# Paired heads in two softmax loops, one activation table set in the stick attention, norms by half rows

### What does this kernel compute?

```python
# ab, head h: one masked softmax over 256 keys; log counts stand in the bias
o = softmax(q @ k.T * hd**-0.5 + bias) @ v
# nsa, head h of group g: three branches, gated
o = g0 * (p_cmp @ v_cmp) + g1 * (softmax(q @ ks.T + bias) @ vs) + g2 * (softmax(q @ kw.T + bias) @ vw)
# stick, head h
z = q @ k.T * hd**-0.5                 # strictly causal
a = exp(z - sum_{later keys} softplus(z))
o = a @ v
def _rms(x, g): return x / sqrt(mean(x*x) + 1e-6) * g
```

### What was edited?

Three parts. (1) The softmax loop of "ab" and "nsa" goes by pairs of jobs, two heads on rows 0 to 63 and 64 to 127; in "nsa" both jobs of a pair are of the same branch. Score matmuls, and the matmuls that weigh V (on columns 0 to 63 and 64 to 127), alternate between the two heads; scratch buffers go from 4 to 6; VectorE scales two jobs behind instead of one; the pipeline is three steps of two jobs deep instead of five of one. The stick attention's score and weighing matmuls alternate too. (2) The stick loop's Abs, Exp, Ln and Copy run under one table set, loaded once ahead of the loop, and each norm starts with an Sqrt on a spare element. (3) The RMS norms' squares and scalings go by halves of 512 columns, each waiting for its own half of the source; TensorE's transposes wait for their own half.

```diff
+        def root_table_act(act, name):
+            act.wait_ge(*vec_done["spare"])
+            act.wait_ge(*act_done.last())
+            act.activation(spare[:, 1:2], spare[:, 0:1], ACT.Sqrt).then_inc(*act_done.up((name, "table")))
         def layer_norm_act(act, name):
+            root_table_act(act, name)
...
         def rms_act(act, name, src):
+            root_table_act(act, name)
             for tt in range(NT):
-                for event in src[tt]:
-                    act.wait_ge(*event)
-                act.activation(R[:, tt, :], X[:, tt, :], ACT.Square, accum_out=ss[:, tt:tt + 1])...
+                for h in range(2):
+                    for event in src[tt][h]:
+                        act.wait_ge(*event)
+                    sl = slice(h * 512, h * 512 + 512)
+                    act.activation(R[:, tt, sl], X[:, tt, sl], ACT.Square, accum_out=nst[:, tt, h:h + 1])...
...
         def rms_dve(dve, name):
             for tt in range(NT):
                 dve.wait_ge(*act_done[name, "squares", tt])
-                dve.tensor_scalar(nrs[:, tt:tt + 1], ss[:, tt:tt + 1], 1.0 / D, RMS_EPS, ALU.mult, ALU.add)...
+                dve.tensor_scalar(nrs[:, tt:tt + 1], nst[:, tt, 0:1], nst[:, tt, 1:2], D * RMS_EPS, ALU.add, ALU.add)...
+            for tt in range(NT):
                 dve.wait_ge(*act_done[name, "root", tt])
                 dve.reciprocal(nrs[:, tt:tt + 1], nrs[:, tt:tt + 1])...
-                dve.scalar_tensor_tensor(R[:, tt, :], X[:, tt, :], nrs[:, tt:tt + 1], GB[:, 0, :], ALU.mult, ALU.mult)...
+                for h in range(2):
+                    sl = slice(h * 512, h * 512 + 512)
+                    dve.scalar_tensor_tensor(R[:, tt, sl], X[:, tt, sl], nrs[:, tt:tt + 1], GB[:, 0, sl], ALU.mult, ALU.mult)...
...
         # stick, scores (weigh the same way)
                 for h in range(2):
                     pe.matmul(ps[b][:, 0:S], kT[r, p, 0:P], qT[r, p, :], start=True, stop=True)
+                for h in range(2):
+                    b, r = 2 * (p % 2) + h, slice(HD * h, HD * h + HD)
                     pe.matmul(ps[b][:, S:384], kT[r, p, P:S], qT[r, p, P:S], start=True, stop=True)...
...
+            act.preload_act_table_set("natural_log_exp_and_others")
             for n in range(8 + 4):
...
         # Softmax.pe
-                for n in range(self.n_jobs + 5):
-                    if n >= 5: ... weigh(pe, m, self.pT[m % 4])
-                    if 3 <= n < self.n_jobs + 3: ... three transposes of job n - 3
-                    if n < self.n_jobs: ... two score matmuls of job n
+                for s_ in range(self.n_pairs + 3):
+                    if s_ < self.n_pairs:
+                        for n in (2 * s_, 2 * s_ + 1): ... waits
+                        for n in (2 * s_, 2 * s_ + 1):
+                            pe.matmul(ps[n % 4][:, S:384], self.q(n)[:, 0:P], self.k(n)[:, 0:P], start=True, stop=True)
+                        for n in (2 * s_, 2 * s_ + 1):
+                            pe.matmul(ps[n % 4][:, 0:S], self.q(n)[:, P:S], self.k(n), start=True, stop=True)...
+                    if 2 <= s_ < self.n_pairs + 2: ... three transposes of each of jobs 2s-4, 2s-3
+                    if s_ >= 3: ... weigh(pe, s_ - 3, (self.pT[n % 4], self.pT[(n + 1) % 4]))
...
         # Softmax.dve, job n
-                        if n >= 1:
-                            inverse(n - 1)
+                        if n >= 2:
+                            inverse(n - 2)
...
         # nsa: rows of a job, and the branch
-            return slice(HD * (n // 2 % 2), HD * (n // 2 % 2) + HD)
+            return slice(HD * (n % 2), HD * (n % 2) + HD)
-            i, par, br = n // 4, n // 2 % 2, n % 2
+            i, par, br = n // 4, n % 2, n // 2 % 2
...
         # nsa weigh
+                    for r, g, _ in heads:
+                        pe.matmul(o[r, 0:S], vcr[q, g, :], pcT[q, g, :], start=True, stop=False)
+                for r, g, pT_ in heads:
+                    pe.matmul(o[r, 0:S], vv[:, 0, g * HD:g * HD + HD], pT_[:, 0:S], start=False, stop=False)
+                for r, g, pT_ in heads:
+                    m = pe.matmul(o[r, P:S], vv[:, 1, g * HD:g * HD + HD], pT_[:, S:384], start=False, stop=(br == 1))
```

More of the change, by code:

```diff
@@ L468, in transposed_pe @@
             for tt in range(NT):
-                for event in ready[tt]:
-                    pe.wait_ge(*event)
                 for h in range(2):
+                    for event in ready[tt][h]:
+                        pe.wait_ge(*event)
                     b = 2 * tt + h
@@ L567, in rms_act @@
         def rms_act(act, name, src):
-            ss = nst[:, 0, 0:NT]
+            root_table_act(act, name)
             for tt in range(NT):
-                for event in src[tt]:
-                    act.wait_ge(*event)
-                act.activation(R[:, tt, :], X[:, tt, :], ACT.Square, accum_out=ss[:, tt:tt + 1]).then_inc(*act_done.up((name, "squares", tt)))
+                for h in range(2):
+                    for event in src[tt][h]:
+                        act.wait_ge(*event)
+                    sl = slice(h * 512, h * 512 + 512)
+                    act.activation(R[:, tt, sl], X[:, tt, sl], ACT.Square, accum_out=nst[:, tt, h:h + 1]).then_inc(*act_done.up((name, "squares", tt)))
             for tt in range(NT):
                 act.wait_ge(*vec_done[name, "mean", tt])
-                act.activation(nrs[:, tt:tt + 1], nrs[:, tt:tt + 1], ACT.Sqrt).then_inc(*act_done.up((name, "root", tt)))
+                act.activation(nrs[:, tt:tt + 1], nrs[:, tt:tt + 1], ACT.Sqrt, scale=1.0 / D).then_inc(*act_done.up((name, "root", tt)))
         def rms_dve(dve, name):
-            ss = nst[:, 0, 0:NT]
             for tt in range(NT):
                 dve.wait_ge(*act_done[name, "squares", tt])
-                dve.tensor_scalar(nrs[:, tt:tt + 1], ss[:, tt:tt + 1], 1.0 / D, RMS_EPS, ALU.mult, ALU.add).then_inc(*vec_done.up((name, "mean", tt)))
+                dve.tensor_scalar(nrs[:, tt:tt + 1], nst[:, tt, 0:1], nst[:, tt, 1:2], D * RMS_EPS, ALU.add, ALU.add).then_inc(*vec_done.up((name, "mean", tt)))
+            for tt in range(NT):
                 dve.wait_ge(*act_done[name, "root", tt])
@@ L586, in rms_dve @@
                     dve.wait_ge(*rows_in[name, "rows"])
-                dve.scalar_tensor_tensor(R[:, tt, :], X[:, tt, :], nrs[:, tt:tt + 1], GB[:, 0, :], ALU.mult, ALU.mult).then_inc(
-                    *vec_done.up((name, "x", tt), (name, "all")))
+                for h in range(2):
+                    sl = slice(h * 512, h * 512 + 512)
+                    dve.scalar_tensor_tensor(R[:, tt, sl], X[:, tt, sl], nrs[:, tt:tt + 1], GB[:, 0, sl], ALU.mult, ALU.mult).then_inc(
+                        *vec_done.up((name, "x", tt, h), (name, "x", tt), (name, "all")))
         def stage_begins(e, own, name):
@@ L639, in conv_pe @@
         def conv_pe(pe):
-            transposed_pe(pe, "conv", X, [[x_in["x"], ident_in["ident"]], []])
+            transposed_pe(pe, "conv", X, [[[x_in["x"], ident_in["ident"]], []], [[], []]])
             stage_begins(pe, mm_done, "conv")
@@ L1324, in stick_pe @@
         def stick_pe(pe):
-            transposed_pe(pe, "stick", X, [[vec_done["ln stick", "x", tt]] for tt in range(NT)])
+            transposed_pe(pe, "stick", X, [[[vec_done["ln stick", "x", tt]], []] for tt in range(NT)])
             stage_begins(pe, mm_done, "stick")
@@ L1370, in weigh @@
                     pe.matmul(ps[b][r, 0:S], V[:, 0, hh_ * HD:hh_ * HD + HD], zb[u][:, h, 0:S], start=True, stop=False)
+                for h in range(2):
+                    hh_, r = 2 * p + h, slice(HD * h, HD * h + HD)
                     m = pe.matmul(ps[b][r, P:S], V[:, 1, hh_ * HD:hh_ * HD + HD], zb[u][:, h, S:384], start=False, stop=True)
@@ L1522, in bass_two_blocks_kernel, with __init__ @@
         class Softmax:
-            def __init__(self, name, n_jobs, q, k, bias, scr, pT, stats, gate, ready, biased, free):
-                self.name, self.n_jobs, self.q, self.k, self.bias = name, n_jobs, q, k, bias
+            def __init__(self, name, n_pairs, q, k, bias, scr, pT, stats, gate, ready, biased, free):
+                self.name, self.n_pairs, self.q, self.k, self.bias = name, n_pairs, q, k, bias
                 self.scr, self.pT, self.stats, self.gate = scr, pT, stats, gate
@@ L1563, in dve @@
-            def dve(self, dve, weighed):
+                for s_ in range(self.n_pairs + 3):
+                    if s_ < self.n_pairs:
+                        for n in (2 * s_, 2 * s_ + 1):
+                            for event in self.ready(n):
+                                pe.wait_ge(*event)
+                            if n >= 4:
+                                pe.wait_ge(*vec_done[name, "biased", n - 4])
+                            else:
+                                for event in self.free(n % 4):
+                                    pe.wait_ge(*event)
+                        for n in (2 * s_, 2 * s_ + 1):
```

(154 more changed lines are left out.)

11 lines of the change are left out of this document (4 added, 7 removed).

### What does the profiler show before the change?

How to read it: one execution, slowest core, us unless ns; L and a number is a source line. 1 busy time by engine, 2 the same in 40 slices (tenths; PEclk the granted TensorE clock), 3 DMA queues, 4 the chain that set the end, 5 groups by cost and what they waited for, 6 DMA issues and landing times.

```text
span 2305.8 us, 34883 instructions
## 1 busy us (share of the span) xinstructions
PE 1834.4 (80%) x14842; PEld 1271.6 (55%) x14842; DVE 815.3 (35%) x1624; ACT 658.3 (29%) x1165; POOL 36.0 (2%) x62
## 2 busy tenths in 40 slices
PE   7868677677668568776667759989996879989997
PEld 7754333333358354333333338579985775569995
DVE  5852111010144342101011046545555454445554
ACT  4321000000034721000000025444444433334443
POOL 0000000000000000000000000100000000000000
PEclk9879888887879789889888869589997975579998
DMA  7429999999964038999999964335554421025550
GB/s 266 147 91 377 418 419 419 419 419 419 418 235 146 1 146 351 418 419 418 419 419 419 418 235 173 72 120 192 191 183 109 168 80 21 16 100 184 183 183 23
DMA packets 85122, 568.03 MB, mean 246 GB/s; under 512 B 9675, under 2 KB 14027, under 8 KB 18363
## 3 DMA queue, kind: packets, MB, share of 16 engines
q1 hardware_dynamic: 79888, 549.63, 60.3%
q0 software_dynamic: 4400, 14.55, 2.6%
q10 hardware_dynamic: 668, 1.49, 0.2%
HBM read 564.54 MB, written 1.10 MB: 245 GB/s over the span
## 4 chain that ended last, share of the span: by engine, by line
PE 52%; DMA 34%; DVE 6%; ACT 5%; issue 2%; POOL 0%; ACTq 0%; SPq 0%; DVEq 0%; POOLq 0%
DMA ring<-in_expert_w_down 17%; DMA ring<-in_expert_w_up 11%; PE ps L408 11%; PE ps L429 5%; PE ps L430 5%; PE ps L431 5%; PE ps L452 5%; PE ps L894 5%; DMA arena<-in_expert_w_down 4%; PE ps L1561 2%; PE ps L1862 1%; PE ps L1560 1%; PE ps L474 1%; PE ps L901 1%; PE ps L878 1%
## 5 line engine op out<-in xcount | busy, mean ns | idle before, releaser
L363 DVE TENSOR_TENSOR wlo<-ring,whi 128x1024 fp32r<-128x1024 f32 x272 | 331.0, 1225 | 336.3 <-ACT whi L357 336.3
L894 PE MATMUL ps<-ring,arena 128*32 128x256 f32 x4096 | 306.3, 425 | 167.0 <-DMA ring<-in_expert_w_up 99.9
L357 ACT ACTIVATE whi<-ring 128x1024 fp32r<-128x1024 f32 x272 | 286.2, 1058 | 384.6 <-PE ps L431 204.5
L429 PE MATMUL ps<-XHL,wlo 128*128 128x256 f32 x1024 | 295.9, 289 | 21.9 <-DVE arena L1929 7.6
L894 PEld LDWEIGHTS ps<-ring,arena 128*32 128x32 f32 x4096 | 125.6, 119 | 319.9 <-DMA ring<-in_expert_w_up 142.9
L430 PE MATMUL ps<-XHL,whi 128*128 128x256 f32 x1024 | 294.0, 287 | 0.0
L431 PE MATMUL ps<-XHL,whi 128*128 128x256 f32 x1024 | 293.7, 287 | 0.0
L429 PEld LDWEIGHTS ps<-XHL,wlo 128*128 128x128 f32 x1024 | 201.0, 196 | 25.4 <-issue 14.6
L1248 DVE COPY arena<-ps 128x256 f32<-128x256 f32 x64 | 27.2, 425 | 513.2 <-PE ps L894 513.2
L430 PEld LDWEIGHTS ps<-XHL,whi 128*128 128x128 f32 x1024 | 201.1, 196 | 0.8
L431 PEld LDWEIGHTS ps<-XHL,whi 128*128 128x128 f32 x1024 | 200.9, 196 | 0.0
(11 more groups left out here) (319 smaller groups left out, 2183.3 us busy)
## 6 DMA issues: line engine op xcount, KB each, us to landing
ring<-in_expert_w_up SPq DMA_DIRECT2D x192, 1024.0 KB, 20.6
ring<-in_expert_w_down SPq DMA_DIRECT2D x64, 1024.0 KB, 21.3
arena<-in_expert_w_up SPq DMA_DIRECT2D x44, 1024.0 KB, 20.4
arena<-in_expert_w_down SPq DMA_DIRECT2D x42, 1024.0 KB, 21.3
R<-in_expert_w_down SPq DMA_DIRECT2D x22, 1024.0 KB, 21.3
ring<-in_w_ffn_gate SPq DMA_DIRECT2D x22, 1024.0 KB, 4.8
ring<-in_w_ffn_up SPq DMA_DIRECT2D x22, 1024.0 KB, 4.8
ring<-in_w_ffn_down SPq DMA_DIRECT2D x22, 1024.0 KB, 4.9
```

What stands on the lines that cost most here:

```text
L357: act.activation(hi, src, ACT.Copy).then_inc(*w_hi.up(k))
L363: dve.tensor_tensor(lo, src, hi.bitcast(F32), ALU.subtract).then_inc(*w_lo.up(k))
L429: pe.matmul(o, wl[:, c, cs_], XH[:, x, :], start=(x == 0), stop=False)
L894: m = pe.matmul(dst[WIN * j:WIN * j + WIN, :], x, w[:, 256 * j:256 * j + 256], start=first, stop=last)
```

### How long did it take before?

| what | value |
|---|---|
| time, median of 3 | 2304.45 us |
| the profiled execution's own time | 2307.58 us |
| its span | 2305.8 us |
| TensorE busy, whole span | 1834.4 us (80%) |
| VectorE busy | 815.3 us (35%) |
| ScalarE busy | 658.3 us (29%) |
| "nsa" softmax, 1890 to 2022 us: TensorE, VectorE, ScalarE busy | 128.11, 58.59, 45.67 us; granted clock 0.50 |
| "ab" softmax, 1480 to 1490 us: TensorE, VectorE, ScalarE busy | 10.00, 5.21, 3.64 us; granted clock 0.50 |
| stick loop, 780 to 790 us: TensorE, VectorE, ScalarE busy | 7.67, 3.15, 8.42 us; granted clock 0.68 |

### Did it help?

New time over old: 0.9428, so faster.

The kernel after takes 2171.68 us (median of 4, 2170.2 to 2178.46) against 2305.01 us, 133 us less: ratio 0.9428, 95% interval 0.9407 to 0.9449. The profiled execution took 2170.39 us, with a span of 2168.6 us. The forecast was 2209 us, between 2178 and 2240.

A forecast was written before the change was run, and what follows sets the result against it. TensorE was taken to bound both softmax loops at clock 0.50. Savings of 43 (nsa), 17 (ab), 13 (stick) and 18 us (norms) sum to 91, plus a few from the clock: 2209 us, between 2178 and 2240.

The forecast's parts named there:

- TensorE was the bound of both softmax loops before: Softmax loops: TensorE busy 128 of 132 us in nsa and all of the time in ab, at granted clock 0.50.
- A pair of jobs goes from 8.8 us to about 6: Softmax loops: overlap takes 40 to 45% off paired matmuls; 43 us over 16 nsa pairs, 17 us over 8 ab pairs.
- May also lift the clock; I count a few us: Softmax loops: fuller array use may lift the granted clock, giving up to 20 us more, of which a few were counted.
- Records stay in order, so two heads overlap only where neighbours alternate: Softmax loops' matmuls: two heads overlap only between alternating neighbours, each weight load costing its turn; 40 to 45% off.
- VectorE's floor: Softmax loops: a pair falls to about 6 us, near VectorE's own 3.7 us busy plus its gaps.
- Norms and tables, 31 us: Stick loop's table loads 13 us; five RMS norms at 3 us and four layer norms at about 1 us, together 18 us.
- The way to a slower kernel, no overlap and a pipeline too deep: Softmax loops: weight loads serialise, VectorE and TensorE wait in turn, 2 us a pair; about 2312 us; chance slower 0.015.

### Why the forecast missed its range

The measured gain is 133 us; the forecast said 96. The direction was right. Two terms were too small: what the overlap takes off TensorE, and what the clock adds.

- **TensorE was the bound of both softmax loops before: right.** It was busy 126.5 of 131.7 us in the nsa loop, at half clock. Why the clock was at half, although TensorE hardly paused, I hadn't asked. Using all rows and columns of the array, with as many matmuls in the same order and nothing overlapping, raised it from 0.50 to 0.92 in that loop and took 91 us off the kernel.
- **"A pair of jobs goes from 8.8 us to about 6": the step that failed.** It took 40 to 45% off the paired matmuls, on the ground that each weight load still costs its turn, and left the clock as it was. Measured, the second head's records start 7 ns behind the first head's, weight loads too, so it comes almost for nothing: the paired matmuls lose half. With pairing at the low clock (half of the rows left out) a pair took 5.1 us, and that kernel 2190.64 us, 83.7 us less than the 2274.31 us of the one with the norms and tables alone. I had 60 us there.
- **"May also lift the clock; I count a few us": mis-sized.** I had the effect and counted some 4 us of at most 20. With the full rows the clock in the nsa loop is 0.91 instead of 0.50, a pair takes 4.0 us, and the kernel 2171.68 us instead of 2190.64: 19 us, nearly all of that bound. Overlap and clock together are the 102.6 us. Alone, the clock brought the nsa loop from 131.7 to 71.0 us and the overlap to 73.6 us, with TensorE still busy 65.8 and 69.7 us of it; both bring it to 61.6 us. The two gains don't add up, since with both TensorE is busy 45.9 us only and VectorE ends the loop.
- **"Records stay in order, so two heads overlap only where neighbours alternate": too strict.** With each head's matmuls issued together the kernel took 2175.71 us. Where a head had two matmuls in a row the heads still ran together, though the second head's first stands behind the first head's second in the program; where it had three they ran one after the other, and TensorE's busy time in the nsa loop rose from 45.9 to 56.7 us.
- **VectorE's floor: right in kind.** I read 3.7 us busy a pair. It now sets 3.42 us a pair in nsa (1.71 us a job); 0.22 us more work on it added 0.14 us to each such job, while 0.29 us more on ScalarE added none to three jobs of four. What lifts the mean to 4.0 us a pair is a wait of some 1.1 us in every fourth job for ScalarE's output copy. The Trainium skill, TensorEngine Tiling (Array Packing), section PSUM Bottleneck, says that tiling speeds up TensorE but not the evacuation of PSUM. This trace agrees: VectorE's bias additions, which read the scores from PSUM, took 557 ns each before and take 549 ns after, and they are the largest share, a quarter, of the nsa loop's chain of waits now.
- **Norms and tables, 31 us: right in sum (31.0 us measured with these parts alone), by luck in part.** The terms were 13 us for the stick loop, five times 3 us for RMS norms and four times 1 us for layer norms; the last two make 19 us, where I wrote 18, and the kernel has six RMS norms, not five. The stick loop had 17 table loads, not the 14 that I counted, and one stands ahead of it now; the stage gave 17.5 us of the 20.5 us of sixteen loads, where I had 13. The ab, ffn0, ple0 and nsa stages, each with one RMS norm, gave 3.9 to 4.7 us each, of which 2.3 us is TensorE's shorter idle time; the ffn1 stage, which has one too, gave nothing (200.0 and 200.3 us). Three layer norms gave nothing: their Sqrt table was off the chain already, and TensorE waits 7.50, 6.82 and 7.15 us there after as it did before.
- **The way to a slower kernel, no overlap and a pipeline too deep: didn't happen.** Both heads' records run together from 7 ns on.

The main cause of the result, then: two 64-row heads now stand next to each other in TensorE's queue. They run at the same time (busy time in the nsa loop 126.5 to 69.7 us at the same clock) and with their full rows the granted clock goes from 0.50 to 0.91 (busy time to 45.9 us); TensorE falls under VectorE, and both softmax loops together shrink from 182.7 to 88.6 us.

Left open: how much of the last step, from 71.0 us with the old loop at the high clock to 61.6 us, comes from the deeper pipeline and six scratch buffers and how much from TensorE's lighter load. That was not tried. The paired kernel at the low clock, the one with the whole array and the one with the heads in turn were run once each. The 4.8 us less in the moe1 stage don't seem to be the change's: with heads issued in turn, otherwise the same kernel, that stage took 521.3 us against 522.3 before.

### What carries over to other kernels?

Look at the granted clock of a stretch before costing a change to its matmuls. A TensorE that is always busy at 0.50 with 64-row matmuls may have two factors to gain, overlap and clock; here each alone took about half off its busy time (126.5 to 69.7 and to 65.8 us), and both brought it to 45.9 us. The floor is the next engine's pace per job, read from its own chain and not from its mean busy share, and past that floor the two don't add up. Put independent small matmuls that lie on different rows or columns next to each other, and alternate them where each has more than two in a row. And look whether a table load is on the chain before crediting its removal.

### What did the runs show of the hardware?

- A TensorE that was busy 126.5 of 131.7 us was granted 0.50 with half of the array's rows or columns in each score and weighing matmul. The same stream with all of them was granted 0.92 (65.8 of 71.0 us busy). Paired matmuls were granted 0.91 (45.9 of 61.6 us busy), and with half of the rows again left out 0.50 (69.7 of 73.6 us busy). In these four runs the clock didn't follow how long TensorE was busy; what differed was the part of the array in use.
- Two heads' float32 matmuls on different row halves, and on different column halves, each with its weight loads, run at once: the second starts 7 ns behind the first, and all scores of a pair take 0.92 us at the high clock. The Trainium skill, TensorE: Matmul & The Clock Gate, Part 3 (The mechanism), gives about 4 ns between the starts of matmuls on different tiles of 32 rows; this trace has 7 ns on halves of 64, or 13 ns where one head's matmuls all stand ahead of the other's.
- The overlap reaches over program order: with one head's two matmuls (four records) ahead of the other's they still ran together; with three matmuls (six records) they ran one after the other, the second head starting 1.36 us behind the first.
